# PEER layer of a streaming encoder: expert values of four tiles by one dense sweep over all v rows instead of gathered rows

**Profiler page.** The page is one execution under the profiler, slowest core; times in us unless marked ns, Lnnn a source line. Parts: engine busy times, 40 slices in busy tenths (PEclk is TensorE's granted clock), DMA queues, the critical chain, the costliest instruction groups (busy, mean ns, idle before and its releaser), DMA issues.

```text
span 3576.6 us, 46348 instructions
## 1 busy us (share of the span) xinstructions
PE 3325.1 (93%) x13366; PEld 2181.3 (61%) x13366; DVE 2879.7 (81%) x6788; ACT 1526.5 (43%) x3463; POOL 2081.5 (58%) x1831
## 2 busy tenths in 40 slices
PE   8999899989999997999799999999978799999987
PEld 7787555444443545676588888788854355555622
DVE  4599664277887977999999999998987798997765
ACT  5335585122442222233355555555543244444432
POOL 6221134055655655777767666676676666666675
PEclk9999999999999998999899999999998999999999
DMA  6415664699999999999999999999999999999999
GB/s 217 134 49 144 142 182 139 202 373 321 367 340 385 353 364 373 396 386 396 405 395 402 395 390 394 408 394 395 389 380 412 385 411 409 411 387 409 376 409 371
DMA packets 437897, 1215.03 MB, mean 340 GB/s; under 512 B 65202, under 2 KB 148310, under 8 KB 436751
## 3 DMA queue, kind: packets, MB, share of 16 engines
q0 software_dynamic: 239616, 872.52, 62.6%
q1 hardware_dynamic: 171738, 304.01, 24.6%
q10 hardware_dynamic: 26293, 35.54, 2.9%
HBM read 1124.32 MB, written 87.60 MB: 339 GB/s over the span
## 4 chain that ended last, share of the span: by engine, by line
PE 54%; DMA 14%; DVE 5%; issue 4%; POOL 3%; ACT 2%; SPq 0%; ACTq 0%; DVEq 0%; POOLq 0%
PE open_q_and_scores_ps L2833 17%; PE open_sums_ps L1942 8%; PE open_rows_ps L2917 5%; PE open_h_T_ps L1956 4%; DMA late_v_rows<-in_peer_v,late_kept_idx 4%; PE open_q_and_scores_ps L2891 4%; PE open_h_T_ps L2811 3%; DMA late_v_rows<-in_peer_v,table_twin_idx 3%; DMA late_u_rows<-in_peer_v,late_kept_idx 2%; PE open_h_T_ps L2742 2%; PE open_q_and_scores_ps L2764 2%; PE open_h_T_ps L2817 2%; PE open_sums_ps L2917 2%; DMA scr_side<-late_side_stage 2%; POOL late_v_rows L2691 1%
## 5 line engine op out<-in xcount | busy, mean ns | idle before, releaser
L2691 POOL DMA_INDIRECT late_v_rows<-in_peer_v,late_kept_idx x573 | 551.7, 963 | 214.7 <-issue 135.2
L2678 POOL DMA_INDIRECT late_u_rows<-in_peer_u,late_kept_idx x320 | 481.3, 1504 | 256.8 <-DVE late_dots L3296 203.8
L3296 DVE CUSTOM_DVE_ANT_0 late_u_rows<-late_u_rows,open_rows_ps 128x1024 f32<-128x1024 f32 x432 | 521.2, 1208 | 13.3 <-DMA late_u_rows<-in_peer_u,late_expert_idx 8.4
L3331 DVE SCALAR_TENSOR_TENSOR late_x<-late_v_rows,late_weights,late_x 128x1024 f32<-128x1024 f32 x368 | 470.8, 1279 | 10.0 <-DMA late_v_rows<-in_peer_v,late_expert_idx 6.8
L2833 PE MATMUL open_q_and_scores_ps<-table_h_T_upper,table_u_T_upper 128*128 128x512 f32 x1024 | 423.6, 414 | 0.0
L2833 PE MATMUL open_q_and_scores_ps<-table_h_T_lower,table_u_T_upper 128*128 128x512 f32 x1024 | 402.2, 393 | 0.0
L2833 PE MATMUL open_q_and_scores_ps<-table_h_T_upper,table_u_T_lower 128*128 128x512 f32 x1024 | 401.0, 392 | 0.0
L2691 POOL DMA_INDIRECT late_u_rows<-in_peer_v,late_kept_idx x259 | 244.3, 943 | 118.1 <-issue 37.9
L1855 POOL DMA_INDIRECT open_u_rows<-in_peer_u,late_expert_idx x115 | 157.6, 1370 | 253.4 <-DVE late_dots L2289 129.3
L2917 PE MATMUL open_sums_ps<-late_v_rows,table_diag 128*128 128x512 f32 (+1 forms) x382 | 199.7, 638 | 63.1 <-DMA late_v_rows<-in_peer_v,table_twin_idx 34.3
L3041 ACT ACTIVATE table_u_T_upper<-open_h_T_ps 128x512 fp32r<-128x512 f32 x256 | 152.4, 595 | 206.3 <-PE open_h_T_ps L2811 206.3
(11 more groups left out here) (478 smaller groups left out, 7906.9 us busy)
## 6 DMA issues: line engine op xcount, KB each, us to landing
table_u_block<-in_peer_u SPq DMA_DIRECT2D x128, 512.0 KB, 7.0
scr_scores<-table_scores SPq DMA_DIRECT2D x32, 896.0 KB, 12.6
open_weight_columns<-in_w_in SPq DMA_DIRECT2D x64, 256.0 KB, 5.9
table_second_scores<-scr_scores SPq DMA_DIRECT2D x4, 4096.0 KB, 15.9
front_w_raw<-in_w_in SPq DMA_DIRECT2D x48, 256.0 KB, 5.2
table_first_scores<-scr_scores SPq DMA_DIRECT2D x3, 4096.0 KB, 16.7
scr_m<-open_gated SPq DMA_DIRECT2D x42, 256.0 KB, 6.1
late_v_rows<-in_peer_v,late_kept_idx POOLq DMA_INDIRECT x573, 9.4
```

Of the source, the lines that this page charges most:

```text
L2678: pool.indirect_dma_start(u[k % U_RING][:], None, io["peer_u"][0], bass.IndirectOffsetOnAxis(ap=rows_of(n), axis=0)).then_inc(s_u[k % U_RI ...
L2691: pool.indirect_dma_start(slot[:], None, io["peer_v"][0], bass.IndirectOffsetOnAxis(ap=rows_of(m), axis=0)).then_inc(arrived, 16)
L3296: dve.tensor_tensor_reduce(u[k % U_RING][:], u[k % U_RING][:], h2_rows, 1.0, 0.0, ALU.mult, ALU.add, dots[:, n % COLS:n % COLS + 1]).then_ ...
L3331: dve.scalar_tensor_tensor(rows[:], slot[:], weight_of(m), rows[:], ALU.mult, ALU.add).then_inc(s_vsum, 1)
```

**Old kernel.**

| | before |
|---|---|
| timed, median of 3 runs | 3692.24 us (3680.2 to 3701.3) |
| span of the profiled execution | 3576.6 us |
| TensorE matmul busy | 3325.1 us (93%) |
| VectorE busy | 2879.7 us (81%) |
| GpSimd busy | 2081.5 us (58%) |
| ScalarE busy | 1526.5 us (43%) |
| moved by DMA | 1215.03 MB, of it 872.52 MB by GpSimd's queue |
| matmuls of the table (three groups of 1024) | 423.6, 402.2 and 401.0 us, overlapping |

**Task.**

```python
s1, s2 = scores of the 8 heads against 128 + 128 keys            # per token
v1, i1 = lax.top_k(s1, 16); v2, i2 = lax.top_k(s2, 16)
cand = (v1[..., :, None] + v2[..., None, :])                     # 256 per head
top, pos = lax.top_k(cand, 16)
idx = ...                                                        # expert i1 * 128 + i2, of 16384
g = jax.nn.softmax(top, axis=-1)
ue, ve = u[idx], v[idx]                                          # 8 heads x 16 experts per token, 1024 wide
act = jax.nn.gelu(jnp.einsum('bd,bhkd->bhk', xb, ue), approximate=False)
return jnp.einsum('bhk,bhkd->bd', g * act, ve)
```

**Modification.** The tabled tiles are still four (now tiles 3 to 6; tiles 0, 1, SHORT = 2 and 7 are gathered). Their v rows are no longer gathered and their scores are no longer picked. An array `gates` in memory, 128 x 128 x 512 words (expert by token), is filled with zeros during attention; when a tabled head has been routed, GpSimd adds its 16 gates per token into it, each by an indirect DMA of 128 words with an add (512 of them). When the table of u is done, a sweep over 128 blocks of v takes gelu(scores) x gates as weights, splits weights and values into upper and lower parts, and TensorE adds three fp32r products per block, tile and half into eight PSUM banks. The list of steps ends at 448 (before: 960); the table's units lie in steps 150 to 320 (before: 150 to 390), those of the sweep in 320 to 448.

```diff
+                    if u.n % ZERO_EVERY == 0 and u.n // ZERO_EVERY < GROUPS:
+                        q = u.n // ZERO_EVERY
+                        pool.dma_start(scr["gates"][:, q * GROUP_BLOCKS:(q + 1) * GROUP_BLOCKS, :].rearrange("p b t -> p (b t)"), zeros).then_inc(s_cleared, 16)
...
-EXP_LAG = 3
+EXP_LAG = 1
...
-TABLE_UNITS, TABLE_STEPS = 2 * NK + 1, (150, 390)
-PICK_STEPS = {t: (398, 444) if t == FIRST_TABLED else (tile_start(t - 1) + 4, tile_start(t) - 2) for t in TABLED}
+TABLE_UNITS, TABLE_STEPS = 2 * NK + 1, (150, 320)
+SWEEP_UNITS, SWEEP_STEPS = NK, (320, 448)
...
-ROUTE_SPANS = ((3, 28, 16, 16), (4, LANE_ROUTES, 28, 144), (LANE_ROUTES, NH * (FIRST_TABLED + 2), 144, 392)) + tuple(
-    (NH * t, NH * (t + 1), tile_start(t - 2) + 12, tile_start(t - 1) - 4) for t in TABLED[2:])
+ROUTE_SPANS = ((3, 28, 16, 16), (4, LANE_ROUTES, 28, 144), (LANE_ROUTES, LAST_PLACED, 144, 299), (LAST_PLACED, HEADS, 300, 368))
+SIDE_LEAD = 9
+PLACE_STEPS = 4
...
+        def load_group(q):
+            sp.wait_ge(s_sout[q % 2].sem, s_sout[q % 2].start + 16 * (q // 2 + 1))
+            if q == 0:
+                for landed in s_landed:
+                    sp.wait_ge(landed, 16 * NH * TOPK)
...
+        def place_gate(R, j):
+            i = R - FIRST_PLACED
+            landed, h = s_landed[i % len(TABLED)], i // len(TABLED)
+            if j == 0:
+                pool.wait_ge(s_done, S0 + R + 1)
+                pool.wait_ge(s_gate, S0 + R + 1)
+                if h:
+                    pool.wait_ge(landed, 16 * TOPK * h)
+            pool.indirect_dma_start(gates_by_place, bass.IndirectOffsetOnAxis(ap=B.place[:, i, j:j + 1], axis=0),
+                                    B.gate[:, i, j:j + 1], None, compute_op=ALU.add).then_inc(landed, 16)
...
+            for R in range(FIRST_PLACED, LAST_PLACED):
+                ready = route_step(R, TOPK - 1) + EXP_LAG + 1
+                for j in spread(ready, ready + PLACE_STEPS, TOPK, n):
+                    place_gate(R, j)
...
+        def sweep(b):
+            q, i = b // GROUP_BLOCKS, b % GROUP_BLOCKS
             if i == 0:
...
+                pe.wait_ge(s_wl.sem, s_wl.start + q + 1)
+            pe.wait_ge(s_vl.sem, s_vl.start + b + 1)
+            uppers, lowers = B.wh[q % GROUP_RING], B.wl[q % GROUP_RING]
+            vh, vl = (part[b % 2][:].rearrange("p k i -> p (k i)") for part in (B.uh, B.ul))
+            for k, bank in enumerate(swept_banks):
...
+                mine = slice(k * P, (k + 1) * P)
+                for n, (w, rows) in enumerate(((uppers, vh), (uppers, vl), (lowers, vh))):
+                    for h in range(2):
+                        ins = pe.matmul(bank[:, h, :], w[:, i, mine], rows[:, h * BANK:(h + 1) * BANK],
+                                        start=(b == 0 and n == 0), stop=(b == NK - 1 and n == 2))
...
+        def upper_values(b):
+
+            rows = block_in(act, NK + b)
...
+            act.activation(B.uh[b % 2][:].rearrange("p k i -> p (k i)"), rows[:], ACT.Copy).then_inc(s_vh.sem, 1)
...
+        def weigh(q):
+
+            dve.wait_ge(s_act.sem, s_act.start + q + 1)
+            dve.tensor_tensor(swept_gates(q), swept_scores(q), swept_gates(q), ALU.mult).then_inc(s_weighed.sem, 1)
...
+        def lower_values(b):
+
+            dve.wait_ge(s_vh.sem, s_vh.start + b + 1)
+            dve.tensor_tensor(B.ul[b % 2][:].rearrange("p k i -> p (k i)"), B.u[(NK + b) % TABLE_RING][:],
+                              B.uh[b % 2][:].rearrange("p k i -> p (k i)").bitcast(F32), ALU.subtract).then_inc(s_vl.sem, 1)
```

More of the change, by code:

```diff
@@ L1330 @@
 COLS = 32
-DIAGS = 8
-EXP_LAG = 3
+EXP_LAG = 1
 HEADS_AHEAD, HEADS_KEPT = 4, 24
 V_LAG, V_LAG_LAST = 12, 5
-VECTOR_LAG, TENSOR_LAG, DIAG_LAG, WEIGHT_LAG = 11, 12, 10, 9
+VECTOR_LAG, WEIGHT_LAG = 11, 9
 NE = NT - 1
-SHORT = 3
-TABLED = range(SHORT + 1, NE + 1)
+SHORT = 2
+GATHERED = (0, 1, SHORT, NE)
+TABLED = range(SHORT + 1, NE)
 FIRST_TABLED = TABLED[0]
 TILE_STEPS = NH * TOPK
-SHORT_START, GATHER_END = TILE_STEPS * SHORT, TILE_STEPS * SHORT + TILE_STEPS // 2
-STEPS = GATHER_END + TILE_STEPS * len(TABLED)
+SHORT_START = TILE_STEPS * SHORT
+LAST_START = SHORT_START + TILE_STEPS // 2
+STEPS = LAST_START + TILE_STEPS
 HEADS = NH * (NE + 1)
@@ L1345 @@
 TABLE_COLS = len(TABLED) * P
[L1346 to L1351, removed]
+TABLE_RING, GROUP_BLOCKS, GROUP_RING = 3, 4, 3
+GROUPS = NK // GROUP_BLOCKS
+ZERO_EVERY = 3
 GATE_AT = (0, 2, 1)
@@ L1375, in head_of, with rows_before, placed_head, side_of @@
         return n // TOPK, n % TOPK
-    if n < GATHER_END:
+    if n < LAST_START:
         return NH * SHORT + (n - SHORT_START) // (TOPK // 2), n % (TOPK // 2)
-    n += TILE_STEPS // 2
-    return n // TOPK, n % TOPK
+    return NH * NE + (n - LAST_START) // TOPK, n % TOPK
 def prompt_tile(t):
     return t if t < SHORT else t - 1
[L1387 to L1426, removed]
+def rows_before(n):
+    return n - AHEAD_ROWS
+def placed_head(R):
+    return R in range(FIRST_PLACED, LAST_PLACED)
+def side_of(R):
+    i = R - FIRST_PLACED
+    return NH * (FIRST_TABLED + i % len(TABLED)) + i // len(TABLED) if placed_head(R) else R
 def kept(R):
-    return R if R < NH * SHORT else R - NH
-def head_end(R):
-    return next(n for n in reversed(range(STEPS)) if head_of(n)[0] == R) + 1
+    return R if R < NH * SHORT else R - NH * (len(TABLED) + 1)
 def spread(first, end, count, n):
@@ L1476, in route_step, with side_step @@
     return ROUTED_AT[R][piece]
+def side_step(R):
+    read = route_step(R - 2, 3) + 1 if R - 2 in ROUTED_AT else 0
+    return max(AHEAD_ROWS + 8, route_step(R, 0) - SIDE_LEAD, read)
 class Weights:
@@ L1505, in __init__ @@
         self.uh, self.ul = ([sb(f"u_T_{n}{b}", [P, KC, P], F32R) for b in range(2)] for n in ("upper", "lower"))
+        with Lent(nc, "right") as swept:
+            self.scores, self.gates = [swept.sb("table_scores1", group)], [swept.sb("table_gates1", group)]
+        with Lent(nc, "right") as swept:
+            self.wh, self.wl = ([swept.sb(f"table_weights_{n}1", group, F32R)] for n in ("upper", "lower"))
         self.hh = sb("h_T_upper", [P, KC, TABLE_COLS], F32R)
-        self.kept = sb("second_scores_kept", [P, NK, KEPT_TOKENS[1]])
@@ L1508, in __init__ @@
[L1508 to L1511, removed]
-        self.twin_idx, self.twin_g = sb("twin_idx", [P, NH, TOPK // 2], U32), sb("twin_gate", [P, NH, TOPK // 2])
[L1513 to L1525, removed]
+        with Lent(nc, "right") as last:
+            self.x2 = [last.sb(f"table_x2_{k}", [P, D]) for k in range(T)]
@@ new lines, in __init__ @@
+        self.stage = [sb(f"scores_out{b}", group) for b in range(2)]
+        self.place, self.gate = sb("place", [P, T * NH, TOPK], U32), sb("gate", [P, T * NH, TOPK])
+        self.twin_idx, self.twin_g = sb("twin_idx", [P, NH, TOPK // 2], U32), sb("twin_gate", [P, NH, TOPK // 2])
+        self.token = sb("token", [P, T, TOPK], U32)
+        self.expert = sb("expert", [P, TOPK], U32)
+        sb("unused", [P, 2800])
+        with Lent(nc, "right") as swept:
+            self.scores.append(swept.sb("table_scores2", group))
+            self.gates.append(swept.sb("table_gates2", group))
@@ L1528 @@
+        with Lent(nc, "right") as swept:
+            for n, parts in (("upper", self.wh), ("lower", self.wl)):
+                parts.append(swept.sb(f"table_weights_{n}2", group, F32R))
+        self.hl = sb("h_T_lower", [P, KC, TABLE_COLS], F32R)
+        self.u = [sb(f"block{b}", [P, D]) for b in range(TABLE_RING)]
+        self.minus = sb("minus_identity", [P, P], F32R)
 class OpeningBuffers:
@@ L1559, in __init__ @@
         with Lent(nc, None) as scored:
-            self.first_kept = scored.sb("late_first_scores_kept", [P, NK, KEPT_TOKENS[0]])
+            first = [scored.sb(f"late_first_{n}", [P, GROUP_BLOCKS, TABLE_COLS]) for n in ("scores", "gates")]
+        with Lent(nc, None) as scored:
+            first += [scored.sb(f"late_first_weights_{n}", [P, GROUP_BLOCKS, TABLE_COLS], F32R) for n in ("upper", "lower")]
         self.h2, self.h2T, self.keysT = sb("h2", [P, D]), sb("h2_T", [P, KC, P]), sb("keys_T", [P, 2 * NH, NK])
@@ L1591, in __init__ @@
             self.table = TableBuffers(nc, lent)
+        for parts, part in zip((self.table.scores, self.table.gates, self.table.wh, self.table.wl), first):
+            parts.insert(0, part)
         half = NH // 2 * 2 * NK
@@ L2458, in experts @@
     s_xnew, s_x2out, s_h2out, s_hTout, s_h2in, s_hin = (after() for _ in range(6))
-    s_x2in, s_scout, s_side, s_sout, s_sin = ([after(), after()] for _ in range(5))
+    s_x2in, s_scout, s_side, s_sout = ([after(), after()] for _ in range(4))
     s_uin = [after() for _ in range(TABLE_RING)]
@@ L2462, in experts @@
     s_uturn, s_uh, s_less, s_ul, s_block, s_stage = (after() for _ in range(6))
-    s_keys, s_spread, s_skept, s_hot, s_pick, s_fpick, s_fold, s_tgelu, s_twt = (after() for _ in range(9))
+    s_landed = p.sems("gates_landed", len(TABLED), start=0)
```

(201 more changed lines are left out.)

331 lines of the change are left out of this document (116 added, 215 removed).

**Outcome.** New time over old: 1.168, so slower.

| | before | after |
|---|---|---|
| timed, median | 3696.77 us (4 runs, 3680.2 to 3706.95) | 4318.24 us (4 runs, 4304.81 to 4330.19) |
| span of the profiled execution | 3576.6 us | 4311.0 us |
| TensorE matmul busy | 3325.1 us (93%) | 3354.3 us (78%) |
| VectorE busy | 2879.7 us (81%) | 2737.8 us (64%) |
| GpSimd busy | 2081.5 us (58%) | 2433.0 us (56%) |

The ratio is 1.168, with a 95% interval of 1.164 to 1.173: the kernel became 621 us slower.

The account below looks back on a forecast made before the run. TensorE and DMA bound the kernel from 1700 us; GpSimd's placements would slow the table. A 3480 us span plus 260 for the longer stretch gives 3740, plus 115 from span to median about 3850 us, range 3600 to 4080.

Parts of the forecast that it names:

- the mechanism: Table's stretch: GpSimd's placements, crowded among the gathers, slow the table below TensorE's pace, adding 210 to 320 us.
- Without the placements, a span of 3480 us: Whole kernel if nothing else moved: table ends at 2660 us, sweep 790, last stores 30; 100 us less.
- a second TensorE pass of 790 us: The sweep: 3072 products of the table's shape at 257 ns each, TensorE's own bound.
- The placements crowd into the 112 steps before the sweep: Steps 189 to 299: 512 indirect DMAs of GpSimd share them with a u and a v gather each.
- the ring of u rows: Table's stretch: with ScalarE's in-order gelu it holds the table back with GpSimd; 210 to 320 us added.
- the in-order gelu: ScalarE in the table's stretch: holds the table back with GpSimd, as the ring of u rows does.
- At the v gather's price: GpSimd before the sweep: 112 x 2.85 + 512 x 0.94 to 1.15 = 800 to 910 us; TensorE wants only 590.
- 2.85 us for the two gathers of a step: GpSimd, each of 112 steps: u gather 1605 ns, v gather 937 ns, some 0.3 us of gaps.
- 115 us between the span and the timed median: Added to the 3740 us span to reach a timed median of about 3850 us.
- 65,536 updates of four bytes: The placements' updates load the DMA queues too, at a price that no row showed.
- its 590 us: Table's stretch at TensorE's pace: 112 steps x 5.3 us.
- The condition named for the other side: A one-word placement costs GpSimd half a microsecond or less; table keeps TensorE's pace, about 3595 us; faster given 0.27.

**Why the prediction missed the size.**

The kernel became slower because 512 one-word placements, each an indirect DMA with an add, stand in GpSimd's list in front of the gathers of the same steps. With the placements taken out alone the changed kernel took 3458 us, 860 us less than its 4318 us and 238 us less than the 3697 us of before. With a memset of about the same length in place of each, and no update in memory, it took 4181 us: holding GpSimd alone brings back 723 of the 860 us.

The forecast was slower, 3850 us, within 3600 to 4080; the direction and the mechanism held, the size did not.

- *Without the placements, a span of 3480 us (the table as before, a second TensorE pass of 790 us, 30 us of stores).* Right as a sum: 3460.4 us without the placements. Two errors in it nearly cancelled, which is luck: the sweep began at 2711 us and not at 2660 us, as the table had begun some 55 us later than before, and it took 731 us and not 790 us (in the changed kernel 726 us, from 3565 to 4292 us).
- *The placements crowd into the 112 steps before the sweep, and GpSimd, not TensorE, then sets the pace of the table, through the ring of u rows and the in-order gelu.* Right, but for one link. GpSimd's waits for VectorE's dots fell to 0.3 us in 1200 us, from 144.2 us in 700 us before, and the table ran at 285 products in 200 us instead of 686. So the ring of u rows no longer held GpSimd up; the link was the late v rows: VectorE stood idle for 900 of the 1423 us ahead of its sums of v rows, and ScalarE's gelu waited 482 us for the dots that stand behind these sums.
- *At the v gather's price, 0.94 to 1.15 us for a placement, the stretch costs 800 to 910 us instead of 590.* This is the term that failed. A placement holds GpSimd for 1.59 us and 0.30 us of gap, 1.89 us; the price was taken from a gather, which copies, and the add costs another 0.6 us: without the add the same instruction took 0.97 us and the kernel 4119 us. Against the middle of the forecast's price this is 512 x (1.89 - 1.05) = 430 us. Some 100 us of it were to be read beforehand: a v gather before was 937 ns with 57.0 us of idle time for 187 of them, 0.30 us each and not 0.3 us to a step, so 1.24 us.
- *Nothing for waits ahead of a head's first placement.* Missing from the sum: 197 us, for 32 heads. Moving the placements six steps later took 186 us off the kernel and left only the ordinary gaps. Neither of the two terms alone explains the miss: at 4119 us without the add and at 4133 us with the later step the kernel still lies above 4080 us.
- *2.85 us for the two gathers of a step, gaps included.* Too much by about 0.3 us: the u gather's 1605 ns, measured where GpSimd waited ahead of it, fell to 1025 ns where it never waited, 30 us in all.
- *115 us between the span and the timed median.* This should not have been added: it was a matter of one profiled execution of before. A run of the changed kernel timed at 4312.75 us had a span of 4311.0 us, and a later run of the kernel before, timed at 3685.16 us, one of 3683.4 us.
- *65,536 updates of four bytes load the DMA queues too.* They do, without being what bounds the stretch: the DMA share was 0.53 in the stretch with them and 0.43 with memsets in their place.

The sum with the measured terms: 3740 + 430 + 197 - 30 - 20 = 4317 us of span, where 4311.0 us were measured. That is closer than the sum is good for, since no run measured its 590 us, the stretch at TensorE's pace, alone.

The condition named for the other side, half a microsecond or less for a placement, was not met: with its gap a placement takes almost four times as much. The rest of the change does give time back, 238 us, when no placement stands in the way; but that run swept zeros, so it does not show a way to keep the gain.

The Trainium skill, "DMA: Bandwidth & Descriptors", in "Anatomy of one DMA — SWDGE (gpsimd) path", calls descriptor generation "small, variable" and says that many descriptors can be emitted before the cost shows. In this case it was not small: 128 words held GpSimd for 0.97 us plain and 1.57 us with the add, and 512 such instructions set the kernel's time; the measurement decides. No run here changed the number of words in one instruction. The same page of the Trainium skill, in its section "SWDGE vs HWDGE vs iDMA", ties an accumulate in a DMA to GpSimd; no run here tried another queue.

What stays open is why the add makes the issue longer; the runs show only that it does.

**What to carry to other kernels.**

In these traces an indirect DMA of 128 rows is paid for by the engine that issues it, by the instruction and not by the byte: 128 words, written plainly, held GpSimd for 0.97 us, as a gather of 512 KB did. Replacing 512 row gathers (268 MB) by 512 word updates saved no issue time at all, and the add made each dearer. Count what one engine's in-order list has to issue in the steps where it is to be issued, not over the kernel: the gathers removed lay behind the table, the placements added lay inside it. And where a list waits for something that hangs on its own newest transfer, let some steps pass before the wait.

**What the runs showed of the hardware that was not expected.**

- An indirect DMA of 128 words took GpSimd 973 ns (median) as a plain write and 1566 ns with an add, with 0.30 us between two.
- With the next instruction always ready a u gather took 1025 ns; where GpSimd had waited for the dot products first, 1605 ns before the change.
- The sweep's 3072 matmuls of 128 x 512 took 726 us, 236 ns each, and 229 ns each where TensorE was busy throughout, as in the window of its line (2894) below; the table's ran at 257 ns with transposes between them.

```profile
3900.00:4100.00 200.00, 200.00 (x874) 163.96 (x873) 1.00 0.97 382
```

- The granted clock in the stretch with the placements was 0.72 on average, between TensorE's two levels of 1.2 and 2.4 GHz, with TensorE busy 693 of 1423 us; without the placements it was 1.00 from 1900 to 2700 us, with TensorE busy some 199 of 200 us. The low clock came with the starvation. That it was no cause here is argued, not tested: TensorE stood idle for half of the stretch, and GpSimd's list accounts for its whole length.
